# Expert weights loaded as eight neighbouring rows per partition, with column halves read in strides

**Trace summary.** The page is one execution under the profiler, slowest core; times in us unless marked ns, Lnnn a source line. Parts: engine busy times, 40 slices in busy tenths (PEclk is TensorE's granted clock), DMA queues, the critical chain, the costliest instruction groups (busy, mean ns, idle before and its releaser), DMA issues.

```text
span 1148.1 us, 12989 instructions
## 1 busy us (share of the span) xinstructions
PE 1086.8 (95%) x5315; PEld 484.7 (42%) x5315; DVE 267.5 (23%) x553; ACT 175.5 (15%) x283; POOL 43.6 (4%) x62
## 2 busy tenths in 40 slices
PE   9999999999998989898989999999999999999996
PEld 8999854333332333233333333332333333333345
DVE  4755114112111202011111121111111111111144
ACT  4546203001010001000000010100000000000044
POOL 0160040000000000000000000000000000000000
PEclk9999999999999999899999999999999999999999
DMA  8654877999999999999999999999999999999960
GB/s 266 208 170 165 357 275 283 398 428 427 428 426 429 428 427 429 429 426 429 428 429 423 430 428 428 428 428 429 427 428 428 427 429 428 429 426 429 426 268 37
DMA packets 51901, 438.00 MB, mean 382 GB/s; under 512 B 5309, under 2 KB 21193, under 8 KB 25001
## 3 DMA queue, kind: packets, MB, share of 16 engines
q1 hardware_dynamic: 50696, 434.18, 91.2%
q0 software_dynamic: 1184, 3.54, 1.0%
HBM read 436.66 MB, written 1.05 MB: 381 GB/s over the span
## 4 chain that ended last, share of the span: by engine, by line
PE 55%; DMA 42%; ACT 1%; DVE 1%; issue 0%; SPq 0%; POOL 0%; DVEq 0%; POOLq 0%; ACTq 0%
DMA ring<-in_exp_w 42%; PE bank L1385 23%; PE bank L1424 8%; PE bank L1105 7%; PE bank L1255 2%; PE bank L1351 2%; PE bank L1329 2%; PE bank L1454 2%; PE bank L1223 1%; PE bank L1234 1%; PE bank L1336 1%; PE bank L1079 1%; ACT work L664 1%; PE bank L1139 1%; PE bank L1302 1%
## 5 line engine op out<-in xcount | busy, mean ns | idle before, releaser
L1385 PE MATMUL bank<-ring,work 128*64 128x512 f32 x1408 | 328.5, 618 | 40.1 <-DMA ring<-in_exp_w 40.1
L1424 PE MATMUL bank<-ring,work 128*64 128x512 f32 x1024 | 226.8, 595 | 6.5 <-ACT work L664 6.5
L1385 PEld LDWEIGHTS bank<-ring,work 128*64 128x64 f32 x1408 | 100.5, 142 | 256.9 <-issue 188.0
L660 ACT ACTIVATE work<-work 128x512 f32<-128x512 f32 x32 | 20.2, 630 | 755.0 <-DVE work L975 755.0
L1424 PEld LDWEIGHTS bank<-ring,work 128*64 128x64 f32 x1024 | 70.7, 137 | 140.6 <-issue 127.9
L1385 PE MATMUL bank<-stream,work 128*64 128x512 f32 x512 | 113.4, 595 | 0.0
L950 DVE COPY work<-bank 128x512 f32<-128x512 f32 x32 | 22.1, 692 | 298.4 <-PE bank L1424 298.4
L971 DVE CAST pick<-half_ident 128x128 fp32r (+1 forms) x32 | 7.3, 227 | 324.8 <-PE bank L1385 324.8
L1105 PE MATMUL bank<-parts 128*128 128x256 f32 x672 | 81.6, 284 | 0.0
L1105 PEld LDWEIGHTS bank<-parts 128*128 128x128 f32 x672 | 80.8, 192 | 0.7 <-issue 0.7
L1385 PEld LDWEIGHTS bank<-stream,work 128*64 128x64 f32 x512 | 35.3, 137 | 69.8 <-issue 68.1
(11 more groups left out here) (209 smaller groups left out, 691.3 us busy)
## 6 DMA issues: line engine op xcount, KB each, us to landing
ring<-in_exp_w SPq DMA_DIRECT2D x144, 2048.0 KB, 23.0
stream<-in_exp_w SPq DMA_DIRECT2D x32, 2048.0 KB, 22.6
work<-in_exp_w SPq DMA_DIRECT2D x16, 1024.0 KB, 23.8
ring<-in_exp_w SPq DMA_DIRECT2D x16, 1024.0 KB, 22.1
stream<-in_w_in SPq DMA_DIRECT2D x15, 1024.0 KB, 5.7
ring<-in_w_out SPq DMA_DIRECT2D x2, 2048.0 KB, 10.2
stream<-in_ple_gate_w SPq DMA_DIRECT2D x2, 2048.0 KB, 24.5
stream<-in_w_branch_pool SPq DMA_DIRECT2D x1, 2048.0 KB, 9.7
```

Of the source, the lines that this page charges most:

```text
L1385: last = mm(ps[q * SLOT:(q + 1) * SLOT, :], xgT[:, k % 4, k // 4, :], rows[:, n * HALF:(n + 1) * HALF], start=False, stop=(k == KD - 1), s ...
L1424: last = mm(y_ps[q * SLOT:(q + 1) * SLOT, :], actT[:, k % 4, k // 4, :], w2u[:, k % 2, q * HALF:(q + 1) * HALF], start=(k == 0), stop=(k = ...
```

**Timings so far.**

- median of 3 runs: 1150.04 us (1147.56 to 1151.46)
- the profiled execution's own time: 1150.18 us
- its span: 1148.1 us
- TensorE busy: 1086.8 us (95%)
- VectorE, ScalarE, GpSimd busy: 267.5, 175.5, 43.6 us
- moved by DMA: 438.00 MB, mean 382 GB/s
- packets: 51901, of which 25001 under 8 KB
- chain that ended last: PE 55%, DMA 42%

**Computes.**

```python
def _moe(h, router_w, router_b, w1, b1, w2, b2):
    logits = (h @ router_w + router_b).astype(jnp.float32)
    top_val, top_idx = lax.top_k(logits, TOP_K)
    gate = jax.nn.softmax(top_val, axis=-1)
    comb = jnp.sum(jax.nn.one_hot(top_idx, N_EXPERTS, dtype=jnp.float32) * gate[..., None], axis=-2).astype(h.dtype)
    out = jnp.zeros_like(h)
    for e in range(N_EXPERTS):
        gu = h @ w1[e] + b1[e]
        g_lin, up = jnp.split(gu, 2, axis=-1)
        g_lin = jnp.minimum(g_lin, SWIGLU_LIMIT)
        up = jnp.clip(up, -SWIGLU_LIMIT, SWIGLU_LIMIT)
        act = (up + 1.0) * (g_lin * jax.nn.sigmoid(SWIGLU_ALPHA * g_lin))
        out = out + comb[..., e:e + 1] * (act @ w2[e] + b2[e])
    return out
```

**Patch.** Partition p now holds rows 8p to 8p + 7 of an expert's matrices, instead of rows 4p to 4p + 3 of each half. Loads bring four units (32 KB in one piece), three (24 KB) or one; all of `w2` comes in one load. To match, the two column halves of the product are no longer the left and the right one, but groups of four columns out of every eight, read with a stride; the gathered rows and the bias rows are split in the same way. The router's weights and the bias rows go to other places in `work` and are loaded at an earlier point of GpSimd's program; the bias rows are read whole.

```diff
@@ -174,12 +174,14 @@
         p_sb = cut(6144, 512).rearrange("p (t n) -> p t n", t=NT)
         pT = cut(6656, 512).rearrange("p (k s) -> p k s", k=2)
         proj_halves = [a.rearrange("p (k n) -> p k n", k=2) for a in (cut(10816, D), gain[:, :])]
-        router_sb = cut(7168, KD * E).rearrange("p (k e) -> p k e", e=E)
+        router_sb = cut(4096, KD * E).rearrange("p (k e) -> p k e", e=E)
         h2T = cut(8768, 2048).rearrange("p (k s) -> p k s", k=KD)
         square_dump = cut(7744, D)
 
 
-        b1_rows = cut(4096, 2 * HALF).rearrange("p (g n) -> p g n", g=2)
+        b1_whole = cut(2048, 2 * D)
+        b1_rows = b1_whole.rearrange("p (g j c) -> p g j c", g=2, c=8)[:, :, :, 0:4]
+        b1_view = b1_parts[:, :, :].rearrange("p g (j c) -> p g j c", c=4)
         xg_rows = cut(0, HALF)
         xgT = cut(512, KD * SLOT).rearrange("p (c q j) -> p c q j", q=2, j=SLOT)
         sel = cut(1024, NT * SLOT).rearrange("p (t j) -> p t j", t=NT)
@@ -282,26 +284,25 @@
 
         block = ctx.enter_context(nc.Block())
 
-        w1_v = exp_w1[0].rearrange("e (q p c) n -> e q p c n", q=2, c=4)
-        w2_v = exp_w2[0].rearrange("e (q p c) n -> e q p (c n)", q=2, c=4)
+        w1_v = exp_w1[0].rearrange("e (p c) n -> e p c n", c=KD)
+        w2_v = exp_w2[0].rearrange("e (p c) n -> e p (c n)", c=KF)
 
         @block.sync
         def _(sp):
-            def load_rows(e, u):
-                q, c = divmod(u, 4)
-                sp.dma_start(ring[:, u:u + 2, :], w1_v[e, q, :, c:c + 2, :]).then_inc(ring_in[u], 16)
-
-            def load_odd_rows(e, u):
-                q, c = divmod(u, 4)
-                sp.dma_start(stream[:, u:u + 2, :], w1_v[e, q, :, c:c + 2, :]).then_inc(odd_in[u], 16)
+            def load_four(e, u):
+                sp.dma_start(ring[:, u:u + 4, :], w1_v[e, :, u:u + 4, :]).then_inc(ring_in[u], 16)
+
+            def load_odd_four(e):
+                sp.dma_start(stream[:, :, :], w1_v[e, :, 0:4, :]).then_inc(odd_in[0], 16)
+
+            def load_last_three(e):
+                sp.dma_start(ring[:, 5:8, :], w1_v[e, :, 5:8, :]).then_inc(ring_in[5], 16)
 
             def load_row(e, u, dst, into):
-                q, c = divmod(u, 4)
-                sp.dma_start(dst, w1_v[e, q, :, c, :]).then_inc(into, 16)
-
-            def load_down(e, u):
-                sp.dma_start(ring[:, u:u + 2, :].rearrange("p a f -> p (a f)"), w2_v[e, (u - KD) // 2])\
-                    .then_inc(ring_in[u], 16)
+                sp.dma_start(dst, w1_v[e, :, u, :]).then_inc(into, 16)
+
+            def load_down(e):
+                sp.dma_start(ring[:, KD:NRING, :].rearrange("p a f -> p (a f)"), w2_v[e]).then_inc(ring_in[KD], 16)
 
             for t in range(NT):
                 sp.dma_start(x_sb[:, t, :], x_d[0, t * P:(t + 1) * P, :]).then_inc(x_in[t], 16)
@@ -341,50 +342,39 @@
             wo_v = w_out[0].rearrange("(k p) n -> p k n", p=P)
             for i in range(2):
                 sp.dma_start(wout_sb[:, 4 * i:4 * i + 4, :], wo_v[:, 4 * i:4 * i + 4, :]).then_inc(wout_in[i], 16)
-            for u in (0, 2):
-                load_rows(0, u)
-            sp.wait_ge(*done("pe", "yp3"))
-            load_odd_rows(1, 0)
+            load_four(0, 0)
             sp.wait_ge(*done("pe", "ya3"))
-            load_odd_rows(1, 2)
+            load_odd_four(1)
             sp.wait_ge(*done("pool", "m3"))
-            for u in (8, 10):
-                load_down(0, u)
-            sp.wait_ge(*done("pe", "wout_low"))
-            load_rows(0, 4)
+            load_down(0)
             sp.wait_ge(*done("pe", "wout3"))
-            load_rows(0, 6)
+            load_four(0, 4)
             sp.wait_ge(*done("pe", "logits1"))
             load_row(1, 4, odd_unit[4], odd_in[4])
 
             def low_even(e, turn):
-                for u in (0, 2):
-                    sp.wait_ge(ring_used[u + 1], turn)
-                    load_rows(e, u)
+                sp.wait_ge(ring_used[3], turn)
+                load_four(e, 0)
 
             def low_odd(e, turn):
-                for u in (0, 2):
-                    sp.wait_ge(odd_used[u + 1], turn)
-                    load_odd_rows(e, u)
+                sp.wait_ge(odd_used[3], turn)
+                load_odd_four(e)
                 sp.wait_ge(odd_used[4], turn)
                 load_row(e, 4, odd_unit[4], odd_in[4])
 
+            def down(e, turn):
+                sp.wait_ge(ring_used[NRING - 1], turn)
+                load_down(e)
+
             def high_even(e, turn):
-                for u in (4, 6):
-                    sp.wait_ge(ring_used[u + 1], turn)
-                    load_rows(e, u)
-                for u in (8, 10):
-                    sp.wait_ge(ring_used[u + 1], turn)
-                    load_down(e, u)
+                sp.wait_ge(ring_used[7], turn)
+                load_four(e, 4)
+                down(e, turn)
 
             def high_odd(e, turn):
-                sp.wait_ge(ring_used[5], turn)
-                load_row(e, 5, ring[:, 5, :], ring_in[5])
                 sp.wait_ge(ring_used[7], turn)
-                load_rows(e, 6)
-                for u in (8, 10):
-                    sp.wait_ge(ring_used[u + 1], turn)
-                    load_down(e, u)
+                load_last_three(e)
+                down(e, turn)
 
             low_even(2, 1)
             high_odd(1, 1)
@@ -493,6 +483,10 @@
 
             pool.wait_ge(*done("dve", "msk1d"))
             g.dma_start(p_sb, p_d[0, 0].rearrange("(t p) n -> p t n", p=P)).then_inc(p_in, 16)
+            g.dma_start(router_sb[:, :, :], router_w[0].rearrange("(k p) e -> p k e", p=P)).then_inc(router_in, 16)
+            for i in range(4):
+                first = 4 * (i % 2)
+                g.dma_start(b1_whole[E * i:E * (i + 1), 0:2 * D - first], exp_b1[0, :, first:2 * D]).then_inc(b1_in, 16)
 
             for i in range(4):
                 pool.wait_ge(*done("dve", f"ya{i}"))
@@ -503,10 +497,6 @@
             proj_v = ple_proj_w[0].rearrange("(k p) (h n) -> p h k n", p=P, h=2)
             g.dma_start(proj_halves[0], proj_v[:, 0, :, :]).then_inc(proj_in[0], 16)
             pool.wait_ge(*done("pe", "pT"))
-            g.dma_start(router_sb[:, :, :], router_w[0].rearrange("(k p) e -> p k e", p=P)).then_inc(router_in, 16)
-            b1_v = exp_b1[0].rearrange("e (g q n) -> q e g n", g=2, q=2)
-            for i in range(4):
-                g.dma_start(b1_rows[E * i:E * (i + 1), :, :], b1_v[i % 2]).then_inc(b1_in, 16)
             for n in range(2):
                 for i in range(4):
                     g.dma_start(b2_rows[n][E * i:E * (i + 1), :], exp_b2[0, :, n * HALF:(n + 1) * HALF]).then_inc(b2_in, 16)
@@ -633,7 +623,7 @@
                 norm_stats(2, t, square_dump)
                 if t == 0:
                     act.wait_ge(b1_in, 64)
-                    a.activation(b1_parts[:, :, :], b1_rows, ACT.Copy).then_inc(*tell("act", "b1_hi"))
+                    a.activation(b1_view, b1_rows, ACT.Copy).then_inc(*tell("act", "b1_hi"))
             for t in range(NT):
 
                 act.wait_ge(*done("dve", f"nm{t}"))
@@ -643,6 +633,7 @@
                 evacuate(f"ppj{i}", ppj[:, i // 2, (i % 2) * HALF:(i % 2 + 1) * HALF], bank[EMBED_BANK[i]][:, :])\
                     .then_inc(*tell("act", f"ppj{i}"))
 
+            act.wait_ge(*done("dve", "b1_lo"))
             embedded(0)
             act.wait_ge(gathered, 1)
             a.activation(xg_rows, xg_ps, ACT.Copy).then_inc(xg_ready, 1)
@@ -891,7 +882,7 @@
             add_x1(2)
             scale_x1(2)
             dve.wait_ge(*done("act", "b1_hi"))
-            v.tensor_tensor(b1_parts[DH:P, :, :], b1_rows[DH:P, :, :], b1_parts[DH:P, :, :].bitcast(f32), ALU.subtract)\
+            v.tensor_tensor(b1_view[DH:P], b1_rows[DH:P], b1_view[DH:P].bitcast(f32), ALU.subtract)\
                 .then_inc(*tell("dve", "b1_lo"))
             add_x1(3)
             evacuate_turned(2, 3, h2T, 3)
@@ -1322,11 +1313,18 @@
             bias((lin_ps, 0))
             embed(2, [0])
 
+            def every_other_four(row, q):
+
+                return row.rearrange("p (j c) -> p j c", c=8)[:, :, 4 * q:4 * q + 4]
+
+            def in_fours(ps):
+                return ps.rearrange("p (j c) -> p j c", c=4)
+
             def gather():
 
                 for t in range(NT):
                     for q in range(2):
-                        last = mm(xg_ps[q * SLOT:(q + 1) * SLOT, :], sel[:, t, :], hn[:, t, q * HALF:(q + 1) * HALF],
+                        last = mm(in_fours(xg_ps[q * SLOT:(q + 1) * SLOT, :]), sel[:, t, :], every_other_four(hn[:, t, :], q),
                                   start=(t == 0), stop=(t == NT - 1), skip_group_check=True)
                 return last
 
@@ -1366,7 +1364,7 @@
                     turn_gates().then_inc(gsel_turned, 1)
 
 
-                w1_parts = [(ps, q, 2 * i + q) for i, ps in enumerate((lin_ps, up_ps)) for q in range(2)]
+                w1_parts = [(ps, q, i) for i, ps in enumerate((lin_ps, up_ps)) for q in range(2)]
```

(9 more changed lines are left out.)

**Estimate beforehand.** The prediction took the experts to be bound by their weights, with DMA queues busy without a break at 428 GB/s. Its sum was 1150 + 3 - 1 + 2 = 1154 us, with a range of 1141 to 1163.

**After the run.** The kernel needs nearly the same time, 0.37% more.

| | before | after |
|---|---|---|
| median | 1149.67 us (8 runs, 1147.39 to 1151.46) | 1153.03 us (8 runs, 1152.27 to 1155.09) |
| ratio of the times | | 1.0037, 95% interval 1.0026 to 1.0048 |
| span of the profiled execution | 1148.1 us | 1150.4 us |
| TensorE busy | 1086.8 us | 1087.4 us |
| DMA packets | 51901 | 38076 |

A forecast was written before the change was run, and what follows sets the result against it.

The forecast's parts named there:

- +3 us at the start: Start of the saturated stretch: first refill waits for row 3 instead of row 1, down load starts 3.5 us later; +3 us.
- -1 us for the small packets: Start of the saturated stretch: router and bias rows, moved earlier, take slow small packets out of it; -1 us.
- +2 us at the end: End of the expert stage: 24 multiplications instead of 16 behind the last expert rows, where 16 took 5.34 us; +2 us.
- nothing for the rate: Queues' rate: longer runs save no cost per packet, as output weights in 4 KB runs already moved at 433 GB/s.
- no hole after the start: After the start: queues never run empty, since a load that opens the chain was issued 25.55 us before it landed.
- The way to be wrong that the prediction named: Queues' rate: fewer, longer transfers lift 428 to 433 GB/s, some 10 us less for about 380 MB, ending at 1144 us.
- The strided halves: TensorE's product: they cost nothing as long as it reads a column at the same speed; about 4% to spare.

**Why the prediction held in its total by luck and missed in three of its steps.**

The forecast was 1154 us with +3 us at the start, -1 us for the small packets, +2 us at the end and nothing for the rate; 1153.03 us was measured. That the total came out so close is luck: two larger terms that it did not have, 6.2 us lost in one hole and 5.3 us won by the rate, nearly cancel, and the +2 us for the end did not appear.

**The main cause of the slower kernel: large loads where the order of the loads changes.** The prediction expected no hole after the start, "since a load that opens the chain was issued 25.55 us before it landed". That lead was read in the last turn alone. At about 600 us the fixed order of loads passes from one pattern to another, and there the later rows of `w1` (4 or 5 to 7) and the rows of `w2` of two experts in a row go to the same places. With loads of 3 and 4 MB each has to wait for TensorE in the running turn; the rate from 590 to 700 us fell from 427 to 403 GB/s, 6.2 us. With only these rows of the four experts around this place loaded in 2 MB and less again, the rate was 427 GB/s and the time fell by 6.0 us (uncertain by 1.7 us), to 0.9985 of the kernel before.

**The rate: "nothing gained" was wrong.** The long stretches moved 431 instead of 428 GB/s, 5.3 us over 750 us. With every load back at two rows (16 KB in one piece), in the new layout, the rate was 428 GB/s and the time that of the kernel before (ratio 1.0). With the number and size of the loads unchanged but `w1` in pieces of 8 KB it was 425 to 426 GB/s and 12.9 us more, about 9 ns for each added piece. The step that failed was to take 433 GB/s, from one window of 10 us of the kernel before, as the rate of the output weights' 4 KB pieces. The records of single packets show 4 KB pieces alone only until about 124 us; behind them come expert weights in pieces of 16 KB, which make 2.5 of the window's 4.3 MB. With 4 KB pieces alone the rate was 411 GB/s (first line), well below the 428 GB/s of the long stretches, so the trace of the kernel before already showed the cost that the prediction did not see:

```profile
116.00:124.00 8.00, 8.00 (x82) 7.15 (x80) 0.00 (x0) 5.75 (x10) 0.00 (x0) 1.00 1.02 411
124.00:130.00 6.00, 6.00 (x30) 5.28 (x29) 1.38 (x2) 0.00 (x0) 0.00 (x0) 1.00 1.06 445
```

The 445 GB/s of the second line are no rate to count on either, as windows of 5 us in the long stretches of the two kernels scatter from 419 to 459 GB/s, far more than the 0.7% in question. The way to be wrong that the prediction named, a rise to 433 GB/s, did come, at about half its size, but the hole outweighed it.

The Trainium skill, "DMA: Bandwidth & Descriptors", section "Bandwidth", puts the least time of a small transfer at about 10.5 ns for each of its packets. Taken as a price for each packet of each engine, 764 fewer packets of 8 KB and more for each engine (by the counts of the two profiles) are an estimated 8 us; the runs here give about 9 ns for each, 7 us. By the same page's section "Where 436 GB/s comes from" the 16 ports carry at most 435 GB/s; the traces agree, as no stretch of 80 us or more is above 433 GB/s.

**The start: the mechanism was right, the size a little high.** +3 us and -1 us were forecast, 2 us together. The first refill started at 197.91 us instead of 194.30 us, and the queues fell behind just there, 350 against 387 GB/s from 195 to 225 us. The windows to 300 us give 1.7 us, and bringing the first loads back to two rows each gave 1.6 us by itself and 1.7 us on top of the run without the hole, each uncertain by about as much. The move of the router and bias rows did not show as time: with it and all loads of two rows the ratio was 1.0, within 1.4 us, so the -1 us is neither shown nor excluded.

**The end: +2 us did not appear.** Behind the last rows stand 24 multiplications instead of 16, as said, but they took 5.37 us where 16 had taken 5.34 us. The difference is TensorE's clock. Before:

```profile
1090.00:1100.00 10.00, 9.85 (x39) 3.61 (x40) 2.68 (x4) 1.38 (x3) 0.00 (x0) 0.83 1.01 431
```

After:

```profile
1090.00:1100.00 10.00, 9.59 (x46) 3.06 (x44) 2.41 (x5) 1.17 (x2) 0.00 (x0) 1.00 1.05 452
```

A granted clock of 0.83 is a stretch partly at 1.2 and partly at 2.4 GHz. The term had taken 5.34 us as the price of 16 multiplications at full clock. At full clock 16 of them took 3.65 us, and the last column of these rows has the wait just before. Three turns of the kernel before:

```profile
913.76 3.65 PE L1385 MATMUL bank<-ring,work 128*64 128x512 f32 x16 [2.41 <-DMA ring<-in_exp_w]
1060.72 3.65 PE L1385 MATMUL bank<-ring,work 128*64 128x512 f32 x16 [0.64 <-DMA ring<-in_exp_w]
1090.15 5.34 PE L1385 MATMUL bank<-ring,work 128*64 128x512 f32 x16 [2.39 <-DMA ring<-in_exp_w]
```

Two turns of the changed kernel:

```profile
1063.10 7.09 PE L1381 MATMUL bank<-ring,work 128*64 128x512 f32 x32 [2.63 <-DMA ring<-in_exp_w]
1092.33 5.37 PE L1381 MATMUL bank<-ring,work 128*64 128x512 f32 x24 [0.41 <-DMA ring<-in_exp_w]
```

The length of the wait alone does not decide the clock: behind 2.39 us it was low, behind 2.41 and 2.63 us it was full. At equal clock the eight multiplications more cost 1.7 us, so the forecast of 2 us had the right size, and the low clock in the last turn of the kernel before hid it in these two profiled executions. Whether it does so in every execution is open.

**The strided halves: right, no cost.** With the new layout and all loads of two rows the ratio was 1.0 (0.9988 to 1.0012). TensorE was busy for 1087.4 us against 1086.8 us, and 64 multiplications of a turn took 13.9 us in both kernels. This agrees with the Trainium skill, "SBUF", section "Door 1: the DMA port swizzle", by which successive reads within one line of 16 bytes run at full rate: the groups of four float32 columns are 16 bytes. No run here read groups of another width.

What stays open: the three parts add up to 2.6 us and the medians to 3.4 us, within the scatter of the runs. And the kernel with both losses taken out won 3.4 us by the ratio, where the rate alone should give about 5 us; in its last two turns TensorE never waits for the queues, so the end there is no longer the queues' alone. How much that takes was not isolated.

**What to carry to other kernels.**

A larger transfer saves a few nanoseconds for each packet and pays in the grain of its waits. Check the places where the order of transfers changes, and not only the steady turns: here one hole of 6.2 us outweighed the 5.3 us that 750 us of higher rate had won. Large loads in the steady turns and small ones at the start and at such a place gave the better kernel here (0.9970 of the time before, 0.9953 to 0.9987). Differences of rate under 1% are to be read over hundreds of microseconds, and a rate should not be taken from a window that ends within a refill, or in which one kind of transfer gives way to another.

**What the runs showed of the hardware.**

- The cost of a piece is visible even at 8 to 32 KB: about 9 ns for each in each of 16 engines, which made 12.9 us of 1408 added pieces. The records of single packets (313, 615, 916 and 1217 ns for 8, 16, 24 and 32 KB) have a fixed part of about 12 ns.
- Pieces of 8 KB from every second row took 314 ns each, and 313 ns where they were single rows in the kernel before: the spacing of the rows cost nothing that matters here.
- The same 16 multiplications took 3.65 us at full clock and 5.34 us at a granted clock partly at its lower level. Both came behind waits of 2.4 us, so the wait's length alone did not decide it.
